# Sink column, low weight parts, value products and the mLSTM squares moved; the first slab loaded in halves

### What does this kernel compute?

```
u = rms_norm(h, attn_norm_w[l])
...                               # projections u @ w_in: q, k, v of the window, q, k, v, gate of the retention
y_ret = silu(rg) * ret
h = h + concatenate([y_attn, y_ret], axis=-1) @ w_out[l]
m = rms_norm(h, ffn_norm_w[l])
h = h + (silu(m @ w_gate[l]) * (m @ w_up[l])) @ w_down[l]
...
x = x + 0.5 * g1 * swiglu(u, ffn1_w_in, ffn1_w_out)
...
z = u @ w_mix + b_mix
y_a = sigmoid(o_m) * rms_norm_2(h_m, mlstm_norm_g)      # h_m: the mLSTM
y_b = forgetting_attention(q_f, k_f, v_f, f_f, ...)
merged = sigmoid(g_a) * (y_a @ w_branch_a) + sigmoid(g_b) * (y_b @ w_branch_b)
x = x + g2 * (merged @ w_out)
...
x = x + 0.5 * g3 * swiglu(u, ffn2_w_in, ffn2_w_out)
```

### What does the change do?

It has several parts. The sink logit, which TensorE put beside the window scores with a one-column matmul for each head and block, is copied by VectorE once for each pair of heads into a fixed column of the bank (column 384), and the scores are put just left of it. In window and forgetting attention the value products of a block are issued one block later, between the score matmuls and the mask matmuls of a later block. In each mLSTM head, ScalarE's squares, logarithm and exponential for the head's norm are placed ahead of the evacuation of the next tile. The low parts of the slabs of the window, retention and forgetting-attention stages are made by VectorE instead of GpSimd. At the start, the first slab is loaded and split in halves, with the first two chunks of `x` loaded one by one between them, and VectorE makes its low parts. `turns_in` is joined with `angles_in`, and `mv_ones` and `m_sc` with other semaphores (left out below).

```diff
@@ -259,6 +259,8 @@
             lo, hi = keys(k // 2)
             return (hi - lo + 1) * P
+        SINK = 3 * P
+
         FIRST = {1: "ff0", 2: "ff1", 3: "mlstm", 4: "ff2"}
         NORM = (1, 2, 4)
         def chunk_free(r, c):
@@ -310,13 +312,16 @@
                 sp.dma_start(dst[:], const_in[:, at:at + n]).then_inc(sem(name), 16)
             sp.dma_start(col[:], cols_in).then_inc(sem("cols_in"), 16)
-            load_wide(None, 2, 0, 0)
-            for c in range(KC // 2):
+            sp.dma_start(raw[:, 0, 0:WC // 2], w_in[0, :, 0:WC // 2]).then_inc(sem("raw_first"), 16)
+            sp.dma_start(h[:, 0:S], x_in[:, 0:S]).then_inc(sem("x_first"), 16)
+            sp.dma_start(h[:, S:2 * S], x_in[:, S:2 * S]).then_inc(sem("x_in0"), 16)
+            sp.dma_start(raw[:, 0, WC // 2:WC], w_in[0, :, WC // 2:WC]).then_inc(sem("raw_in0"), 16)
+            for c in range(1, KC // 2):
                 load_x(c)
             load_wide(None, 2, 0, 1)
             load_wide(None, 2, 2, 0)
-            load_const(blk, P, P, "turns_in")
-            load_const(rot, 2 * P, P, "turns_in")
+            load_const(blk, P, P, "angles_in")
+            load_const(rot, 2 * P, P, "angles_in")
             load_const(sin, 5 * P + S, S, "angles_in")
             load_const(cos, 5 * P, S, "angles_in")
             load_const(ident, 0, P, "const_in")
@@ -390,10 +395,8 @@
                 else:
                     pool.wait_ge(sem("w_lo"), primed(n + 4))
-            pool.wait_ge(sem("w_hi"), 1)
-            nc.gpsimd.tensor_tensor(wlo[:, 0, 0:WC], raw[:, 0, 0:WC], whi[:, 0, 0:WC].bitcast(F32), ALU.subtract).then_inc(sem("w_lo"), 1)
-            pool.wait_ge(sem("w_lo"), primed(2))
-            low_loop(2, SLAB["ff0"], WC)
+            pool.wait_ge(sem("w_lo"), primed(SLAB["out"] + 2))
+            low_loop(SLAB["out"] + 2, SLAB["ff0"] - SLAB["out"], WC)
             after_norm(1)
             low_loop(SLAB["ff0"] + 4, N_FF - 4, WC)
             low_loop(SLAB["down0"], N_DOWN, DC)
@@ -403,7 +406,9 @@
             low_loop(SLAB["down1"], N_DOWN, DC)
             low_loop(SLAB["mlstm"], 2, WC)
             after_norm(3)
-            low_loop(SLAB["mlstm"] + 4, SLAB["ff2"] + 2 - SLAB["mlstm"] - 4, WC)
+            low_loop(SLAB["mlstm"] + 4, SLAB["fox"] - SLAB["mlstm"], WC)
+            pool.wait_ge(sem("w_lo"), primed(SLAB["merge"] + 2))
+            low_loop(SLAB["merge"] + 2, SLAB["ff2"] - SLAB["merge"], WC)
             after_norm(4)
             low_loop(SLAB["ff2"] + 4, N_FF - 4, WC)
             low_loop(SLAB["down2"], N_DOWN, DC)
@@ -411,15 +416,19 @@
         @block.tensor
         def _(pe):
-            def slab(n, s, b, uses, ih, il, chunks, first=True, last=True, ready=None, part=None):
+            def slab(n, s, b, uses, ih, il, chunks, first=True, last=True, ready=None, part=None, halved=False):
                 lo, hi = part or (0, len(chunks))
-                if lo == 0:
+                if lo == 0 and halved:
+                    pe.wait_ge(sem("w_first_lo"), 1)
+                elif lo == 0:
                     pe.wait_ge(sem("w_lo"), primed(n + 1))
                 if lo == 0 and first:
                     pe.wait_ge(sem(f"evac{b}"), primed(uses))
                 for j in range(lo, hi):
                     k = chunks[j]
+                    if halved and k == KC // 2:
+                        pe.wait_ge(sem("w_lo"), primed(n + 1))
                     if ready:
                         pe.wait_ge(sem(ready[0]), primed(ready[1] + k + 1))
                     W = slice(j * P, j * P + P)
@@ -429,9 +438,9 @@
                 if hi == len(chunks):
                     mm.then_inc(sem("mm_done"), 1)
-            def wide(name, i, per, s, ready=None, ih=xh, il=xl, part=None):
+            def wide(name, i, per, s, ready=None, ih=xh, il=xl, part=None, halved=False):
                 slab(i * per + (SLAB[name] + s), s % 2, s % 2, i * (per // 2) + (TILE[name] + s) // 2, ih, il,
-                     range(KC), ready=ready, part=part)
+                     range(KC), ready=ready, part=part, halved=halved)
             def norm_sum(r, at=6):
                 pe.wait_ge(sem("ssum"), primed((KC - 1) * (r + 1)))
@@ -495,28 +504,30 @@
                     pe.wait_ge(sem("rope_part"), p * 2 - 1)
                 nc.tensor.matmul(bank[6][:], rot[:], rraw[:, p % 2, :], start=True, stop=True).then_inc(sem("rope_rot"), 1)
-            def win_scores(t, b):
+            def win_scores(t, b, beside=lambda: None):
                 lo, hi = keys(b)
                 W = window(2 * b)
                 if b > 0:
                     pe.wait_ge(sem("probs"), t * 8 + 2 * b)
-                elif t == 0:
-                    pe.wait_ge(sem("rope_out"), primed(2))
                 else:
-                    pe.wait_ge(sem("ret_decayed"), t * 2)
+                    pe.wait_ge(sem("sink"), t * 2 + 2)
+                    if t == 0:
+                        pe.wait_ge(sem("rope_out"), primed(2))
                 C = slice(lo * P, (hi + 1) * P)
                 for e in range(2):
                     H = slice(e * DH, e * DH + DH)
-                    nc.tensor.matmul(bank[2 + e][:, 0:W], qall[H, t, b * P:(b + 1) * P], kf[H, C], start=True, stop=False, skip_group_check=True)
+                    nc.tensor.matmul(bank[2 + e][:, SINK - W:SINK], qall[H, t, b * P:(b + 1) * P], kf[H, C], start=True, stop=False,
+                                     skip_group_check=True)
+                beside()
                 for e in range(2):
                     dst = bank[2 + e]
                     if b > 0:
-                        nc.tensor.matmul(dst[:, 0:P], identb[:], geb[:], start=False, stop=b == NB - 1, skip_group_check=True)
+                        mm = nc.tensor.matmul(dst[:, SINK - W:SINK - W + P], identb[:], geb[:], start=False, stop=b == NB - 1,
+                                              skip_group_check=True)
                     if b < NB - 1:
-                        nc.tensor.matmul(dst[:, W - P:W], identb[:], leb[:], start=False, stop=True, skip_group_check=True)
-                    nc.tensor.matmul(dst[:, W:W + 1], ident[:], c1("sink", t + e * (AH // 2)), start=True, stop=True,
-                                     skip_group_check=True).then_inc(sem("scores"), 1)
+                        mm = nc.tensor.matmul(dst[:, SINK - P:SINK], identb[:], leb[:], start=False, stop=True, skip_group_check=True)
+                    mm.then_inc(sem("scores"), 1)
             def win_turn(t, k):
                 pe.wait_ge(sem("probs_scaled"), primed(t * 8 + (k + 1)))
@@ -612,8 +623,12 @@
                 for b in range(NB):
                     win_turn(t, 2 * b)
                     win_turn(t, 2 * b + 1)
-                    if b + 1 < NB:
-                        win_scores(t, b + 1)
+                    if b == 0:
+                        win_scores(t, 1)
+                    elif b + 1 < NB:
+                        win_scores(t, b + 1, beside=lambda: win_values(t, b - 1))
+                    else:
+                        win_values(t, NB - 2)
                     if b == 1:
                         wide("ret", t, 4, 1, part=(0, 3))
                         ret_turn(t, 0)
@@ -628,7 +643,7 @@
                             wide("ret", t, 4, j, part=(lo, hi))
                     if b == 2:
                         ret_turn(t, 1)
-                    win_values(t, b)
+                win_values(t, NB - 1)
                 ret_keys_turn(t)
                 ret_scores()
                 pe.wait_ge(sem("evac0"), primed(t * 2 + (TILE["ret"] // 2 + 2)))
@@ -646,7 +661,7 @@
             for p in range(N_ATT):
                 if p == 0:
-                    wide("att", 0, 2, 0, ready=("z_lo", 0))
+                    wide("att", 0, 2, 0, ready=("z_lo", 0), halved=True)
                     continue
                 if p == 2:
                     wide("att", 0, 2, p, part=(0, 2))
...
@@ -830,8 +846,10 @@
                     fox_turn(t, 2 * b + 1)
                     if b == 0:
                         fox_turn_values(t, i, s - 1)
-                    if b + 1 < NB:
-                        fox_scores(t, tt, b + 1)
+                    if b == 0:
+                        fox_scores(t, tt, 1)
+                    elif b + 1 < NB:
+                        fox_scores(t, tt, b + 1, beside=lambda: fox_values(t, b - 1))
                     for part in BESIDE[b]:
                         if isinstance(part, tuple):
                             j, lo, hi = part
@@ -843,8 +861,10 @@
                         elif more and part < 2:
                             fox_sums(t + 1, i, s + part, part)
                         elif more:
-                            fox_scores(t + 1, 1 - tt, 0)
-                    fox_values(t, b)
+                            fox_scores(t + 1, 1 - tt, 0, beside=lambda: fox_values(t, NB - 2))
+                        elif part == 2:
+                            fox_values(t, NB - 2)
+                fox_values(t, NB - 1)
```

(102 more changed lines are left out.)

### Where does the old version spend its time?

How to read it: one execution, slowest core, us unless ns; L and a number is a source line. 1 busy time by engine, 2 the same in 40 slices (tenths; PEclk the granted TensorE clock), 3 DMA queues, 4 the chain that set the end, 5 groups by cost and what they waited for, 6 DMA issues and landing times.

```text
span 2036.0 us, 27473 instructions
## 1 busy us (share of the span) xinstructions
PE 1993.7 (98%) x9500; PEld 1591.8 (78%) x9500; DVE 829.4 (41%) x1264; ACT 763.8 (38%) x1186; POOL 737.8 (36%) x294
## 2 busy tenths in 40 slices
PE   8999999999999999999989999999999999999999
PEld 6677778888888788888867776667788887888887
DVE  5577674432233543342383344444311264222200
ACT  5344343232322322232255555655522343232211
POOL 2222224444443344444413332222244433444443
PEclk9999999999999999999999999999999999999999
DMA  4211235553322555552212221111233323333322
GB/s 154 60 42 52 58 108 196 188 183 93 110 99 76 180 190 202 185 178 96 88 61 75 62 72 52 52 52 53 69 97 93 103 84 93 93 103 93 104 97 98
DMA packets 56643, 210.75 MB, mean 104 GB/s; under 512 B 6288, under 2 KB 7056, under 8 KB 56592
## 3 DMA queue, kind: packets, MB, share of 16 engines
q1 hardware_dynamic: 56592, 210.08, 32.1%
HBM read 207.96 MB, written 2.10 MB: 103 GB/s over the span
## 4 chain that ended last, share of the span: by engine, by line
PE 70%; issue 20%; POOL 4%; DVE 3%; ACT 2%; DMA 0%; POOLq 0%; SPq 0%; ACTq 0%; DVEq 0%
PE bank L427 62%; POOL wlo L379 4%; PE bank L461 2%; PE bank L781 1%; PE bank L796 1%; PE bank L807 1%; PE bank L716 1%; DVE xl L1422 1%; PE bank L816 1%; DVE sqn L1416 0%; ACT whi L885 0%; DVE wlo L1429 0%; ACT Dm L1246 0%; PE bank L483 0%; PE bank L788 0%
## 5 line engine op out<-in xcount | busy, mean ns | idle before, releaser
L379 POOL TENSOR_TENSOR wlo<-raw,whi 128x1024 fp32r<-128x1024 f32 (+1 forms) x288 | 732.4, 2543 | 1253.6 <-ACT whi L885 1253.6
L427 PE MATMUL bank<-xh,whi 128*128 128x512 f32 x1688 | 679.5, 403 | 9.2 <-DVE xl L1408 2.8
L427 PE MATMUL bank<-xh,wlo 128*128 128x512 f32 x1688 | 659.0, 390 | 0.0
L427 PE MATMUL bank<-xl,whi 128*128 128x512 f32 x1688 | 658.2, 390 | 0.0
L885 ACT ACTIVATE whi<-raw 128x1024 fp32r<-128x1024 f32 (+1 forms) x298 | 330.5, 1109 | 612.3 <-PE bank L427 595.9
L427 PEld LDWEIGHTS bank<-xh,whi 128*128 128x128 f32 x1688 | 317.6, 188 | 85.2 <-issue 10.4
L427 PEld LDWEIGHTS bank<-xl,whi 128*128 128x128 f32 x1688 | 317.8, 188 | 69.1 <-issue 6.7
L427 PEld LDWEIGHTS bank<-xh,wlo 128*128 128x128 f32 x1688 | 317.4, 188 | 67.2
L427 PE MATMUL bank<-acth,whi 128*128 128x512 f32 x528 | 205.6, 389 | 0.9 <-POOL wlo L379 0.9
L427 PE MATMUL bank<-acth,wlo 128*128 128x512 f32 x528 | 205.4, 389 | 0.0
L427 PE MATMUL bank<-actl,whi 128*128 128x512 f32 x528 | 205.4, 389 | 0.0
(11 more groups left out here) (320 smaller groups left out, 1975.7 us busy)
## 6 DMA issues: line engine op xcount, KB each, us to landing
raw<-w_dram SPq DMA_DIRECT2D x250, 512.0 KB, 3.6
adaw<-ada_dram SPq DMA_DIRECT2D x72, 512.0 KB, 4.3
raw<-wd_dram SPq DMA_DIRECT2D x48, 704.0 KB, 4.1
h<-x_dram SPq DMA_DIRECT2D x4, 512.0 KB, 7.0
out_dram<-h SPq DMA_DIRECT2D x8, 256.0 KB, 3.7
rel<-rel_dram SPq DMA_DIRECT2D x1, 513.0 KB, 5.4
crow<-c_dram SPq DMA_DIRECT2D x1, 512.0 KB, 3.6
gates_raw<-gates_dram SPq DMA_DIRECT2D x1, 384.0 KB, 4.8
```

The source lines that it names most:

```text
L379: nc.gpsimd.tensor_tensor(wlo[:, s, 0:width], raw[:, s, 0:width], whi[:, s, 0:width].bitcast(F32), ALU.subtract).then_inc(sem("w_lo"), 1)
L427: mm = nc.tensor.matmul(proj[b][:], w[:, s, W], v[:, k, :], start=first and j == 0 and a == 0, stop=last and j == len(chunks) - 1 and a == ...
```

### How long did it take before?

| what | value |
|---|---|
| median of 3 executions | 2038.18 us (2038.1 to 2040.18) |
| the profiled execution, its own time | 2037.86 us |
| its span from the first to the last instruction | 2036.0 us |
| TensorE (PE) busy | 1993.7 us, 98% |
| TensorE weight loads (PEld) busy | 1591.8 us, 78% |
| VectorE (DVE) busy | 829.4 us, 41% |
| ScalarE (ACT) busy | 763.8 us, 38% |
| GpSimd (POOL) busy | 737.8 us, 36% |
| of that the 288 low parts of slabs on GpSimd, 2543 ns each | 732.4 us |
| DMA queue, share of 16 engines | 32.1% |
| mean granted TensorE clock | 0.998 |

### What was expected?

TensorE, 98% busy, was taken to bound the kernel. Terms 9 (mLSTM) + 5 (sinks) + 1 (start) - 1 (late low parts) + 1 (values) = 15 us; 2038.2 - 15 = 2023 us, range 2015 to 2032 us.

### Faster or slower?

Run time went down by 1.0%.

The changed kernel took 2017.11 us (median of 4, 2016.25 to 2020.54), against 2038.56 us (2038.1 to 2040.18) for the kernel before on the same chip. The ratio is 0.9897, with a 95% interval of 0.9879 to 0.9914: 21.4 us, or 1.0%, faster. The profiled spans are 2014.9 and 2036.0 us.

What follows compares the result with a forecast made beforehand.

Steps and rivals of the forecast that it cites:

- ScalarE's order in the mLSTM heads: mLSTM head ends: squares before the next tile's evacuation make `hm` ready before TensorE comes, closing all 9.0 us of waits.
- The sink matmuls: Window attention: 32 sinks at 0.20 us leave TensorE's row, together 6.4 us; 5 us counted, since something else may fill a part.
- VectorE's low parts: Slab low parts: freeing VectorE of stalls counts zero, TensorE mostly not waiting; 1 us lost at slabs with late low parts.
- The later value products: Value products issued later: they only change the order, 1 us gained.
- The start in halves: Kernel start: TensorE begins about 2 us earlier, but later chunks keep the old order; 1 us gained.
- The rival: Low parts queue behind softmax on VectorE; TensorE waits 0.6 us in about 45 slabs, 27 us, about 2050 us; slower 0.05.

### Why the prediction came out in direction, and low in size

The kernel went from 2038.56 to 2017.11 us; 2023 us had been forecast, from a sum of 15 us. The measured time lies inside the stated range of 2015 to 2032 us, and the gain is 21.4 us. The largest cause is that ScalarE does the mLSTM heads' squares before it evacuates the next tile: 9.8 us, near half. The 6.4 us that the sum lacked are mostly the value products (2.5 us more than forecast), a reordering that it did not have (1.6 us), the mLSTM heads (0.8 us more) and late low parts that cost less than 1 us.

- **ScalarE's order in the mLSTM heads, forecast as 9.0 us.** Right. ScalarE waited 4.74 us for the next tile and did the squares of the head's norm only afterwards, so TensorE stood at the transposes of `hm`. With that order alone put back, the kernel took 2028.27 us, TensorE waited 9.0 us there again, and 9.8 us came back at the four head ends. That each place is worth about 0.2 us more than its wait fits with how matmuls are shown, busy for 390 ns while the next follows after 227 ns; by that an estimated 0.16 us of each gap is hidden.
- **The sink matmuls, forecast as 5 us.** Right in size, but only together with the low parts on VectorE. With the sinks alone on TensorE again the window and retention stage is 5.2 us longer, 0.17 us on average for each of 30 sinks. With every part but the low parts in place, the stage is only 1.15 us shorter than before (158.13 to 156.98), less than the 1.6 us that a reordering of the retention's query products gives by itself (told below). The forecast gave nothing for the low parts, so that its 5 us for the sinks came out is luck: they needed the low parts beside them.
- **VectorE's low parts, forecast as zero, less 1 us for late ones.** This is the step that failed. It said that TensorE was not waiting for VectorE or GpSimd in most steps, and added the parts up as if each kept its worth beside the others. The reason was true of the kernel before, and there the low parts are indeed worth nothing in this stage. It stopped being true once the sinks had left TensorE's row: with the low parts back on GpSimd, the stage is 6.3 us longer, and TensorE waits in seven places, 3.8 us in all, for VectorE's scaling of the probabilities, of which eight in 32 take 1.7 to 2.6 us beside a GpSimd low part instead of 0.35 to 0.42. All of the loss lies at these seven places. So the 5.2 us of the sinks and the 6.3 us of the low parts are largely one gain, which needs both. That it is the sinks that the low parts need, and not the moved value products, is seen from two runs: with only the value products put back the stage is still 6.7 us shorter than before, with only the sinks put back it is 2.3 us shorter, which the query products (1.6) and the values (0.6) account for. The sinks without the low parts were not run alone. The price of low parts on VectorE was small: 0.7 us in forgetting attention with all parts in place and none there when they were added alone, and one wait of 2.1 us near 28 us.
- **The retention's query products, placed behind its keys on VectorE, not in the sum.** In the kernel before, TensorE waited 1.3 us in four places for the keys (`rkf`). With the low parts and this order alone added to it, the stage was 1.64 us shorter, all of it at these four places, and the same gain stood there with the low parts back on GpSimd. So the order is worth 1.6 us.
- **The later value products, forecast as 1 us.** Undersized. With them back at the end of their block the kernel took 2021.32 us, and 3.5 us came back in the two attention stages, 2.8 of it in forgetting attention and merge. They do more than change the order: where they stand between scores and masks, 0.07 to 0.15 us are saved each time. A pause of 0.35 us in the weight loads is gone there, so the time saved is only a part of it.
- **The start in halves, forecast as 1 us.** Not shown. The first matmul starts 2.2 us earlier, as said, but the second slab starts later (19.19 us instead of 16.51): the later chunks of `x` come later, and in the profiled execution TensorE's clock was halved from 10.8 to 17.6 us, over the first slab. With the start as before, the kernel took 2017.93 us against 2017.11, no difference by the intervals.
- **The rival, 45 late low parts at 0.6 us each for about 2050 us.** Did not come. VectorE's low part takes 1.22 us instead of GpSimd's 2.5, the scalings no longer take 1.7 to 2.6 us, and only one low part of these stages came late, by 2.1 us.

The stretches of the two kernels add up so: start -0.3, window and retention -7.5, the feed-forwards -0.4, mLSTM -10.1, forgetting attention and merge -2.8, in all -21 us. The -7.5 us divide into -1.6 for the query order, -5.1 for sinks with low parts, and -0.7 for the value products.

### What carries over to other kernels?

Cost a change that joins several parts stage by stage and jointly: a stall that nobody waits for (VectorE's 2.4 us beside GpSimd) becomes the wait that comes last as soon as another part shortens the row of work that covered it. Before a gain is put down to one part of a run, look at which places it comes from: the run with the low parts alone was 1.6 us shorter in its stage, and all of it belonged to a reordering that came along. On an in-order engine, look for a short piece of critical work that is queued behind a wait for something later; moving it ahead gave 9.8 us here. When TensorE is full, the number of small matmuls and of changes of its array shape is what is left: 0.17 us for a one-column matmul, 0.07 to 0.15 us for a group that shares its change of shape with another.

### What did the runs show of the hardware?

- Granted clock. Every profiled execution has time at half clock (1.2 GHz) in its first 75 us, 6.8 us in seven kernels and 10.2 us in the eighth, in one piece or in pieces of 3.4 us, and not at one place, even where the code up to there is the same: the changed kernel has one piece from 10.8 us, the one with only the mLSTM order put back two, from 12.7 and 43.4 us. Windows of the changed kernel (columns: stretch, length, then PE, PEld, DVE, ACT and POOL busy, PEclk, DMA share, GB/s):

```profile
8.50:10.80 2.30, 1.73 (x6) 0.94 (x6) 1.44 (x2) 1.30 (x2) 0.00 (x0) 1.00 1.02 395
10.80:17.60 6.80, 5.14 (x13) 3.87 (x13) 5.29 (x7) 5.43 (x8) 0.00 (x0) 0.50 1.05 393
```

  and of the kernel with the low parts on GpSimd, which loads and splits the first slab in the same way:

```profile
8.50:10.80 2.30, 1.73 (x6) 0.97 (x6) 0.88 (x2) 1.29 (x2) 0.00 (x0) 1.00 0.94 370
10.80:17.60 6.80, 4.65 (x20) 3.23 (x19) 5.85 (x8) 5.67 (x9) 0.00 (x0) 1.00 1.03 384
...
60.00:66.00 6.00, 3.70 (x19) 2.65 (x17) 4.41 (x7) 4.22 (x9) 2.02 (x1) 0.98 0.13 53
66.00:74.00 8.00, 7.46 (x26) 5.08 (x27) 5.54 (x19) 1.73 (x5) 0.34 (x1) 0.59 0.20 66
```

  The first fell to half at 10.8 us, the second at 65.8 us, as the kernel before did at 66.9 us. Ahead of both places TensorE had been idle for a part of the time: it was busy 1.73 of the 2.30 us ahead of the first, and 3.70 of the 6.00 us up to 66 us in the second. But the second kernel was as idle ahead of 10.8 us and kept its clock there. By the second retention slab the two stand at 75.98 and 75.97 us. The Trainium skill's page "TensorE: Matmul & The Clock Gate", section "What's actually happening", says that the clock is set by how busy the array has been recently; the idle time ahead of the falls agrees, but which of the gaps trips it is left open here. The kernel with low parts on GpSimd had a further 10.2 us at half clock at about 1062 us, which cost it 3.1 us; others had 3.4 or 6.8 us or none there. So two profiles of near kernels can differ by 3 us by this alone, and they are best compared stretch by stretch.
- At a change between arrays of 128*64, 64*128 and 128*128 the weight loads shown pause for 0.17 to 0.55 us ("issue"). In window and forgetting attention, saving one such pause of 0.35 us shortened the way between the slab matmuls around it by 0.07 to 0.15 us only.
- A scaling of 128x384 on VectorE took 2.46 us beside a GpSimd low part of 2.40 us that had started first, and 0.42 us elsewhere.
